# The DeltaNet chain of a core's own tokens, chunk by chunk, against the same chain as affine maps of the state, with outputs by tile of four chunks

## What was changed

A chunk's step is an affine map of the state: `S' = (egl - solved x kbg) S + solved x vb`. The change makes `solved x kbg` and `solved x vb` of every chunk ahead, 64x64 matrices of a chunk and a head, in eight batches of 16 matmuls (`span_map(i)`: a tile's map for even `i`, what is added for odd `i`), each copied from `T` to SBUF by ScalarE (`take_maps`). Four batches stand ahead of C's `SC` products, four after the chain's first four steps. A step is then four matmuls on the map (L3090) beside two VectorE instructions for `carry = SB * egl + added` (L3452) and one subtraction (L3456). `held`, the queries' product and `r` leave the steps: they are made for a whole tile (`outputs(t)`, `deltas(t)`) after steps 6, 8, 12 and 15, and `Mt x r` for two tiles after step 14 and two at the end. C's products inside chunks are cut in four pieces (`c_within`), and now go to `J`; VectorE's shared instructions move to other steps.

```diff
+        maps = [m.rearrange("p (c n) -> p c n", c=PER_TILE) for m in spans]
...
+            def span_map(i):
+                t, added = divmod(i, 2)
+                if i >= 4:
+                    need(pe, "maps_ready", 4)
+                for n, pair, odd in SPREAD:
+                    if n // PER_TILE == t:
+                        _, c, ps, _ = place(n)
+                        u, to = t * H + 2 * pair + odd, i % 4 * P + pair * D
+                        lhs, rhs = (solved[ps, u, :], vb[ps, t, odd, pair, :]) if added else (kbg[ps, u, :], solved[ps, u, :])
+                        last = mm(T[odd * D:(odd + 1) * D, c, to:to + D], lhs, rhs, start=True, stop=True)
+                done(last, "maps_ps")
+            def step(n):
+                t, c, _, _ = place(n)
+                need(pe, "maps_ready", 2 * t + 2)
+                need(pe, "SB_ready", n) if n else None
+                for pair, odd, d in HEADS:
+                    last = mm(K[d, n % 2, pair * D:(pair + 1) * D], maps[2 * t][d, c, pair * D:(pair + 1) * D],
+                              SB[d, n, pair, :], start=True, stop=True)
+                done(last, "step_ps")
+            def outputs(t):
+                need(pe, "r_ready", t) if t else need(pe, "maps_ready", 2 * NT)
+                chunks = range(t * PER_TILE, (t + 1) * PER_TILE)
+                by_head(queried, D, lambda d, pair, _, tokens: kvc[d, pair, tokens], lambda d, pair, n, _: SB[d, n, pair, :],
+                        chunks)
+                done(by_head(held, D, lambda d, pair, n, _: kbgT[d, 2 * t + pair, place(n)[2]],
+                             lambda d, pair, n, _: SB[d, n, pair, :], chunks), "held_ps")
...
+            need(pe, "kbgT_ready", 2)
+            need(pe, "solved_ready", 2)
+            for i in range(4):
+                span_map(i)
             need(pe, "tmp_ready", PRE_LEVELS)
             need(pe, "qg_ready")
             done(by_head(J, D, lambda d, pair, _, tokens: qg[d, pair, tokens], lambda d, pair, n, _: SC[d, n, pair, :]), "oSC_ps")
...
+            WITHIN = {4: range(0, 4), 5: range(4, 8), 7: range(8, 12), 9: range(12, OWN_UNITS)}
+            OUTPUTS = {6: 0, 8: 1, 12: 2, 15: 3}
             for n in range(OWN_CHUNKS):
-                t, c, ps, _ = place(n)
-                need(pe, "SB_ready", 2 * n) if n else None
-                for pair, odd, d in HEADS:
-                    last = mm(held[ps, odd, pair * D:(pair + 1) * D], kbgT[d, 2 * t + pair, ps], SB[d, n, pair, :],
-                              start=True, stop=True)
-                done(last, "held_ps")
-                last = by_head(T, D, lambda d, pair, _, tokens: kvc[d, pair, tokens], lambda d, pair, n, _: SB[d, n, pair, :], [n])
-                need(pe, "r_ready", n + 1)
...
+                step(n)
+                if n < 4:
+                    span_map(4 + n)
+                if n == 4:
+                    need(pe, "oC_ready")
                     need(pe, "acc_ready", 1 + PRE_LEVELS)
-                    for u in range(OWN_UNITS):
-                        t, h = divmod(u, H)
-                        for c in range(PER_TILE):
-                            ps, n_out = slice(c * CHUNK, (c + 1) * CHUNK), 2 * t + h // 2
-                            last = mm(T[ps, 2 + h % 2, n_out * D:(n_out + 1) * D],
-                                      acc[ps, h % 2, n_out * CHUNK:(n_out + 1) * CHUNK],
-                                      rows[ps, t, R_CI + h * D:R_CI + (h + 1) * D], start=True, stop=True)
-                    done(last, "oMC_ps")
-                if n == LAG:
-
-                    need(pe, "oC_ready")
-                if n >= LAG:
-                    delta_within(n - LAG)
-            for n in range(OWN_CHUNKS - LAG, OWN_CHUNKS):
-                last = delta_within(n)
-            done(last, "oMB_ps")
+                if n in WITHIN:
+                    last = c_within(WITHIN[n])
+                    if n == 9:
+                        done(last, "oMC_ps")
+                if n in OUTPUTS:
+                    outputs(OUTPUTS[n])
+                if n == 14:
+                    need(pe, "oC_ready", 2)
+                    delta_within(0)
+                    delta_within(1)
+            delta_within(2)
+            done(delta_within(3), "oMB_ps")
...
+            def take_maps(first):
+                need(act, "maps_ps", first + 4)
+                for i in range(4):
+                    done(do(maps[first + i], T[:, :, i * P:(i + 1) * P], ACT.Copy), "maps_ready")
+            take_maps(0)
             need(act, "oSC_ps")
             done(do(o[:, 2:4, :], J[:, :, :], ACT.Copy), "oC_ready")
+            take_maps(4)
...
+            def deltas(t):
+                need(dve, "held_ps", t + 1)
+                done(tt(r[:, t, :, :, :].rearrange("p o a d -> p o (a d)"),
+                        vb[:, t, :, :, :].rearrange("p o a d -> p o (a d)"), held[:, :, t * P:(t + 1) * P], SUB), "r_ready")
...
             need(dve, "egl_ready", 2)
             for n in range(OWN_CHUNKS):
-                t, c, ps, _ = place(n)
-                need(dve, "held_ps", n + 1)
-                done(tt(r[ps, t, :, :, :].rearrange("p o a d -> p o (a d)"),
-                        vb[ps, t, :, :, :].rearrange("p o a d -> p o (a d)"), held[ps, :, :], SUB), "r_ready")
-                need(dve, "dS_ps", n + 1)
-                need(dve, "SB_ready", 2 * n) if n else None
+                t, c, _, _ = place(n)
+                need(dve, "maps_ready", 2 * t + 2)
+                need(dve, "SB_ready", n) if n else None
                 for pair in range(2):
-                    done(stt(SB[:, n + 1, pair, :], SB[:, n, pair, :], egl[:, 2 * t + pair, c:c + 1], dS[:, pair, :], M, A),
-                         "SB_ready")
-                if n == 2:
+                    done(stt(carry[:, pair, :], SB[:, n, pair, :], egl[:, 2 * t + pair, c:c + 1],
+                             maps[2 * t + 1][:, c, pair * D:(pair + 1) * D], M, A), "carry_ready")
+                need(dve, "carry_ready", 2 * n + 2)
+                need(dve, "step_ps", n + 1)
+                done(tt(SB[:, n + 1, :, :].rearrange("p a d -> p (a d)"), carry[:, :, :].rearrange("p a d -> p (a d)"),
+                        K[:, n % 2, 0:2 * D], SUB), "SB_ready")
+                if n == 3:
+                    gate(2)
+                if n in (7, 9, 13):
+                    deltas((7, 9, 13).index(n))
+                if n == 11:
                     need(dve, "oMC_ps")
                     need(dve, "oC_ready")
-                    done(tt(o[:, 2:4, :], o[:, 2:4, :], T[:, 2:4, :], A), "oC_ready")
-                if n == 4:
+                    done(tt(o[:, 2:4, :], o[:, 2:4, :], J[:, :, :], A), "oC_ready")
+                if n == 14:
                     squared_lengths(1)
-                if n == 5:
-                    gate(2)
+            deltas(3)
             need(dve, "oMB_ps")
             for odd in range(2):
                 by = factor[:, 3, :].rearrange("p (n o) -> p o n", o=2)[:, odd, :]
-                ins = tt(o_heads[0][odd], T[:, odd, :].rearrange("p (n d) -> p n d", d=D), over(by, D), M)
+                ins = tt(o_heads[0][odd], queried[:, odd, :].rearrange("p (n d) -> p n d", d=D), over(by, D), M)
             done(ins, "oB_steps")
             need(dve, "oB_steps")
             done(tt(o[:, 0:2, :], o[:, 0:2, :], J[:, :, :], A), "oB_steps")
```

## What the kernel has to compute

```
S_t = a_t (I - b_t k_t k_t^T) S_{t-1} + b_t k_t v_t^T,   o_t = S_t^T q_t

def step(s, xs):                       # one chunk; w, u from triangular solves
    v_new = u_n - w_n @ s
    o = (q_n * exp(gc_n)) @ s + qk_n @ v_new
    s = s * exp(g_last) + (k_n * exp(g_last - gc_n)).T @ v_new
    return s, o
```

## Baseline

| | |
|---|---|
| median of 3 runs | 1357.49 us (1356.78 to 1361.28) |
| the profiled execution, its own time | 1370.0 us |
| its span, on the slowest core (core 4) | 1368.0 us |
| the other cores' spans | 1338.6 to 1359.6 us |
| last matmul batch ahead of the chain (`SC`, L2931) | 1095.4 to 1098.4 us |
| the chain, first `held` to the last state | 1098.1 to 1143.2 us |
| B's rows handed to the queue | 1154.3 us |
| the next stage's first instructions | 1158.7 us |

### Profiler output for the unedited kernel

How to read it: one execution, slowest core, us unless ns; L and a number is a source line. 1 busy time by engine, 2 the same in 40 slices (tenths; PEclk the granted TensorE clock), 3 DMA queues, 4 the chain that set the end, 5 groups by cost and what they waited for, 6 DMA issues and landing times. The chain is left out here.

```text
span 1368.0 us, 46091 instructions; the slowest of 8 cores (1338.6 to 1368.0 us)
## 1 busy us (share of the span) xinstructions
PE 1195.4 (87%) x20819; PEld 1038.7 (76%) x20819; DVE 601.1 (44%) x1339; ACT 463.1 (34%) x986; POOL 281.4 (21%) x296
## 2 busy tenths in 40 slices
PE   2699898999999999999999999699876575799976
PEld 2588788889999999999999998577665564556744
DVE  3753554455353453543535310424146343626544
ACT  3634333443334334333343221412163100604522
POOL 0240342141241221312403100010023220200121
PEclk9799999999999999999999999899965555559978
DMA  7611102102113111022020115460000011833541
GB/s 200 167 51 64 34 34 64 34 34 63 49 34 79 34 48 52 31 79 49 33 79 19 60 36 163 131 203 2 4 6 6 4 33 46 276 108 95 178 120 63
DMA packets 76576, 98.05 MB, mean 72 GB/s; under 512 B 12771, under 2 KB 64329, under 8 KB 76246
## 3 DMA queue, kind: packets, MB, share of 16 engines
q1 hardware_dynamic: 72800, 89.72, 22.2%
q0 software_dynamic: 2272, 5.02, 1.0%
q10 hardware_dynamic: 1310, 0.37, 0.1%
HBM read 80.17 MB, written 15.48 MB: 70 GB/s over the span
## 5 line engine op out<-in xcount | busy, mean ns | idle before, releaser
L1660 PE MATMUL p_pj<-p_x_high,p_w_high 128*128 128x256 f32 x672 | 202.3, 301 | 24.9 <-DVE p_w_low L2057 24.4
L1660 PE MATMUL p_pj<-p_w_high,p_x_high 128*128 128x264 f32 (+3 forms) x704 | 220.0, 313 | 1.4 <-DVE p_w_low L2057 1.4
L1660 PE MATMUL p_pj<-p_w_high,p_x_low 128*128 128x264 f32 (+3 forms) x704 | 202.7, 288 | 0.6 <-issue 0.6
L1660 PE MATMUL p_pj<-p_w_low,p_x_high 128*128 128x264 f32 (+3 forms) x704 | 203.2, 289 | 0.1
L1660 PE MATMUL p_pj<-p_x_high,p_w_low 128*128 128x256 f32 x672 | 190.3, 283 | 0.0
L1660 PE MATMUL p_pj<-p_x_low,p_w_high 128*128 128x256 f32 x672 | 190.2, 283 | 0.0
L1660 PEld LDWEIGHTS p_pj<-p_x_high,p_w_high 128*128 128x128 f32 x672 | 128.2, 191 | 28.4 <-issue 24.6
L1660 PEld LDWEIGHTS p_pj<-p_w_high,p_x_high 128*128 128x128 f32 (+1 forms) x704 | 132.0, 188 | 11.1 <-issue 1.5
L1660 PEld LDWEIGHTS p_pj<-p_w_low,p_x_high 128*128 128x128 f32 (+1 forms) x704 | 132.3, 188 | 3.3
L1660 PEld LDWEIGHTS p_pj<-p_w_high,p_x_low 128*128 128x128 f32 (+1 forms) x704 | 132.4, 188 | 3.0 <-issue 0.2
L1660 PEld LDWEIGHTS p_pj<-p_x_low,p_w_high 128*128 128x128 f32 x672 | 128.6, 191 | 0.6
(11 more groups left out here) (641 smaller groups left out, 2393.6 us busy)
## 6 DMA issues: line engine op xcount, KB each, us to landing
p_x_raw<-in_x_fm SPq DMA_DIRECT2D x32, 512.0 KB, 5.4
p_x_rows<-in_x_rows SPq DMA_DIRECT2D x16, 1024.0 KB
work<-in_w_in SPq DMA_DIRECT2D x8, 1024.0 KB, 11.0
work<-in_w_in SPq DMA_DIRECT2D x12, 512.0 KB, 8.4
att_rows<-p_rows SPq DMA_DIRECT2D x20, 256.0 KB, 2.8
wo<-in_w_out SPq DMA_DIRECT2D x6, 512.0 KB, 6.5
c_kT<-att_rows SPq DMA_DIRECT2D x10, 256.0 KB, 4.5
work<-in_x_fm SPq DMA_DIRECT2D x2, 1024.0 KB, 9.9
```

What stands on the lines that cost most here:

```text
L1660: last = mm(out, lhs[a], rhs[b], start=start and n == 0, stop=stop and n == 2)
```

## Forecast, written ahead of the run

It took TensorE-VectorE handshakes and `delta_within`'s four serial matmuls as the bound, 2.75 us a chunk. The chain ends 15.2 us earlier, the queue leaves 12.5: 1357.5 - 12.5 = 1345.0 us, range 1339.5 to 1350.0.

## On the chip

Faster: a run takes 0.85% less time than it did.

The changed kernel took 1353.4 us (median of 20 runs) against 1361.4 for the kernel before (median of 20): ratio 0.9915, 95% interval 0.9894 to 0.9936. That is 11.6 us (8.7 to 14.4) of 1361.4; 12.5 of 1357.5 was forecast. The ratio is of the fast executions alone (in two of the twenty, one die ran at a lower clock, and they took 1406 us); the two medians are of all, and differ by 8.0 us. The kernel before had a median of 1357.5 in its first three executions and 1361.4 in these twenty: 1353.4 lies above the forecast range of 1339.5 to 1350.0 as it stands, and inside it when the ratio is put on the 1357.5 that the forecast started from (1346.0). The profiled execution took 1363.1 us, 9.7 more than the median, with a mean granted clock of 0.891 on its slowest core where the others had 0.906 to 0.923. So the stage is compared, and not that execution's own time.

A forecast was written before the change was run, and what follows sets the result against it.

The forecast's parts named there:

- What bound it: Late chunks: VectorE's waits for `held` and `dS` and four serial `delta_within` matmuls set a 2.75 us pitch; neither engine full.
- Ahead of the chain: TensorE before step 0: 256 records at 28.3 ns, 7.25 us; ScalarE's four copies, 2.2 us, hidden under the `SC` products.
- The steps: Chain pitches: bare 1.08 us, with map batch 1.38, C's quarter 1.7, outputs 2.25, after step 14 2.65.
- rival 1: Full clock throughout the chain: bare steps 0.84 us, others 0.24 less; gain 16 us, 1341.5; chance 0.2.
- the sum of the chain: Step times added up: VectorE starts B's rows at 1131.0 in place of 1146.25, 15.2 us earlier.
- a pause above 0.2 us between steps: Sign of being wrong: TensorE pausing between chain steps for longer than 0.2 us.
- The gate on VectorE: D's gate, 1.22 us, between state 4 and step 4's carry: step 4 at 1107.35, step 5 at 1109.1.
- What is late next: C's and D's rows: D's out at 1136.1, then 5.7 us of SyncE's queue holds ready B's rows from 1139.0 to 1141.8.
- The stated sign: In the changed profile, GpSimd would sit idle until some 33 us later than its gate weights.
- The sum: The stage's end moves 12.5 us, not 15.2, and the whole kernel with it: 1357.5 to 1345.0.
- The rule of the drain: TensorE's tiling changes: 0.16 us each taken; draining a whole matmul, 0.31, at 25 changes costs some 4 us, gain 8.5.
- The meeting at B's end: GpSimd's last instruction meets VectorE's last four for B, bringing the gain nearer 11.5 than 12.5 us.

The follow-up runs named there:

- b4: Kernel before with only the queries' product and delta_within batched by tile, no maps; B's rows start 49.6, next stage 62.1 us after the last C product.
- b1: a1 with TensorE's and VectorE's wait for the maps only at a tile's first step; next stage 45.5 us after the last C product.
- a1: Changed kernel with SyncE's stores reordered: attention, B's last state, C's rows, D's rows, B's rows; ratio 0.9852, next stage 46.4 us after the last C product.
- a2: Kernel before with a1's order of stores; ratio 0.9979, next stage 64.6 us after the last C product.
- a3: Changed kernel with two extra, unused VectorE reductions in B's tail; B's rows ready 42.8, next stage 50.4 us after the last C product.
- c1: Changed kernel with GpSimd's two D instructions ahead of its four for C; ratio 0.9907, next stage 49.2 us after the last C product.
- c2: Changed kernel with c1's GpSimd order, a1's queue but D's rows ahead of the state, and b1's waits; ratio 0.9903, next stage 47.7 us.
- c3: c2 with one delta_within batch after step 13, one after 14, and C's squared lengths behind the last deltas; ratio 0.9887, next stage 46.4 us.
- d1: c3 with D's VectorE gate moved from the chain to ahead of the wait for the last C product; ratio 0.9878, next stage 44.0 us.
- b3: a1 with all outputs, deltas and delta_within behind step 15; B's rows start 41.4, next stage 53.9 us after the last C product.

## Review

### Why the prediction held, and where it did not

1. *What bound it.* Right: two handshakes a chunk. b4 shows that they, and not the batches, were most of the cost.
2. *Ahead of the chain.* 28.3 ns a record for 256 records: step 0 at 7.3, forecast 7.2. Copies hidden.
3. *The steps.* With a map batch 1.28, forecast 1.38; with C's quarter 1.63 at the low clock, forecast 1.7; with outputs 1.73 (step 6, on the five cores with a low clock there) and 1.85 (step 12), forecast 2.25; bare 1.23, forecast 1.08; after step 14 2.5, forecast 2.65. Step 12's 1.85 is VectorE's: the sum of C's outputs, 1.22 us, which the forecast had hidden, stands ahead of its carry, and it is 1.85 on core 2 too, where the mean clock from step 12 to 13 is 0.96. The bare steps missed by the handing over. It was read at one place, from TensorE to VectorE, behind one wait (0.05), and taken for both ways, where 0.11 to 0.14 stood; b1 took 0.09 of it back. At full clock, which rival 1 had for the whole chain, steps with C's quarter took 1.29, with outputs 1.17 and bare 0.99 (rival 1: 0.84). It came for a third of the chain, and the forecast had none of it. Together B's rows started at 33.0 where 36.4 was forecast: the sum of the chain was 3.4 too dear. On core 0, where B's rows started at 33.7, the three steps with outputs make 2.6 of it, about half by the clock and half by their size, and C's quarters at full clock 0.4; the pause gave 0.6 back. The prediction had named a pause above 0.2 us between steps as a sign of being wrong. It came: 1.11 us between steps 9 and 10 on core 0, and 1.11 and 0.84 on two other cores. By its own sign the prediction was wrong there; the clock, which it had not counted on, gave more than the pause took. So the sum of the chain came as near as it did in part by two misses that went opposite ways.
4. *The gate on VectorE.* Step 5 came 1.8 us after step 4, as forecast.
5. *What is late next.* Right, and it decides: from the squared lengths to D's rows 1128.78 to 1139.55 = 10.8, forecast 10.8; GpSimd's scaling lost its extra microsecond. The queue took 6.4 where 5.7 was summed, since the four state transfers took 3.2 in place of 2.44. B's rows waited 3.8, forecast 2.8. a1, a2 and a3 show it from three sides. The stated sign (GpSimd idle "some 33 us later") was muddled: it sat idle 44 us ahead of C's scaling, 32.7 before.
6. *The sum.* 14.3 of the stage against 12.5: D's rows 2.7 better with the chain, the queue 0.7 and the step from B's issue to the next stage 0.3 worse, by the table. Had the queue not been in the way, as in a1, 17.9. The whole kernel's 11.6 does not bear the sum out more closely than the stage does: its interval holds 12.5 and reaches 14.4. And c1, c2, c3 and d1 also gain 2.4 to 3.7 us less as a whole (12.7, 13.3, 15.4 and 16.6 by their ratios) than in the stage (15.1, 16.6, 17.9 and 20.3). Where the rest goes wasn't traced; what follows the stage takes 195 to 202 us, the median of the cores, from kernel to kernel, with no order in it. The forecast let the stage's gain pass whole to the end of the kernel, and that step is not shown.
7. *The rule of the drain.* The Trainium skill's "TensorEngine Tiling (Array Packing)", Key Properties, says that changing the tiling mode drains TensorE. The prediction priced that at a whole matmul, 0.31. From a step's start to the map batch's 0.62 us passed (1109.06 to 1109.68), its loads taking 0.50 of it. So a change costs about 0.12, and the 4 us of that reading were not there. Of the Trainium skill's "GPSIMD Engine Reference", Specifications: that VectorE instructions with two SBUF inputs contend with GpSimd agrees with every meeting above (pairs of carries took 2.06 to 2.59 us in place of 0.48). The meeting at B's end that the prediction drew from it, worth 1 us, did not come in the changed kernel: GpSimd ended at 1139.52 and VectorE's pair began at 1139.64.

What stays open: the whole kernels' ratios do not rank the versions behind a1; their intervals overlap (a1's 0.9852 beside d1's 0.9878), and only the stage's own times do, at 0.7 us between executions. b3's execution took 12 us more than a1's, of which the stage explains 7.5. Why TensorE pauses by "issue" around step 9, and sometimes not, wasn't tried, nor what makes the clock rise. All times of the stage are of one profiled execution of each kernel.

### What to carry to other kernels

A recurrence whose step is a handshake of two engines is made faster by taking the state's map out of it beforehand, though the matmuls grow (here 256 records net): what counts is the number of handings over in a step, and what can be laid between steps. When a chain is cut by 18 of 49 us, list what hung beside it: here the rows that had been out 30 us ahead came last, and a queue in written order held the rest for 4 us. Before moving work of GpSimd, look which VectorE instructions it will meet.

### What was not expected of the hardware

- A pair of VectorE's carries (two SBUF inputs) that met a GpSimd instruction ended 0.1 to 0.3 us after that one: 2.59, 2.20 and 2.06 us in place of 0.48. Instructions with one input in PSUM (1.22 and 1.29 us) ran beside GpSimd at their usual length.
- A bare step is 1.23 us at the low clock and 0.99 at full. With 64 records of outputs behind it, it is 1.73 and 1.17: at full clock the outputs cost 0.2 us. The clock rose on all cores of the changed kernel and, with the outputs taken out of the chain (b3_late), on two of eight.
- A second wait on a semaphore that was met long ago added 0.1 us to a handing over.
- Small matmuls on eight places run at 17 to 18 ns a record after a wait. Runs of 384 records take more, pauses by "issue" among them: 28.3 ns each on the core of the earlier trace rows (26.8 to 29.7 on the eight cores), and 28.4 at the median behind b3's last state (28.3 to 29.7 on the four cores with a clock of 0.50, 25.0 to 27.1 on the three with 0.79 to 0.81).
